# The out2 projection in two parts of its contraction, the first inside the last delta group and half of it in plain fp32

## What was changed

- The order of the gate tiles becomes bz 0 to 5, hg 0 to 7, bz 6 and 7, and they are spread over gaps 1 to 8 of the last delta group. They use three PSUM banks; the fourth (NEAR_BANK) holds the near scores, now made in four rounds of two heads in gaps 2 to 5. ScalarE copies each round to SBUF. The HGRN outputs follow in gap 6, one sum for the norms of the HGRN heads and of the six delta heads that are already done in gap 7, and their gated norms in gap 8.
- out2 is cut in its contraction. Its first 14 blocks (EARLY_K), those of the 8 HGRN heads and the first 6 delta heads, are 16 tiles in gaps 9 to 18 of the last delta group. Even tiles are mixed as before; odd ones are plain, with the fp32 weights as landed and the fp32 heads.
- The last 2 blocks, those of the last two delta heads, follow the group: two loads of 1 MB (kind late), each with 8 output tiles by 2 blocks, with the weights as the stationary operand and 64 short matmuls in all. Their sums (x and its remainder as separate columns) are added to x3 from PSUM by VectorE.
- The norms after the last group handle 64 columns (two heads) instead of 256.
- The bytes loaded are the same.

```diff
--- before.py
+++ after.py
@@ -61,6 +61,7 @@
 LATE_AT = {KT * (n + 1) // (LATE_ADA + 1): 3 * KT - LATE_ADA + n for n in range(LATE_ADA)}
 H_PARTS = [19, 21, 27]
 FIRST_ADA = [i for k in range(KT) for i in (k, KT + k)]
+EARLY_K = KT - 2
 IN2 = {"hq": 0, "hf": 8, "hi": 16, "hg": 24, "bq": 32, "bk": 36, "bv": 40, "bz": 48}
@@ -118,11 +119,13 @@
         delta_tiles(g + 1)
         for h in heads:
             hgrn_tiles(h)
-    for tag in ("hg", "bz"):
-        for h in range(HEADS):
+    for tag, heads in (("bz", range(0, 6)), ("hg", range(HEADS)), ("bz", range(6, 8))):
+        for h in heads:
             add(tag, h, "in2", IN2[tag] + h, "own")
     for j in range(KT):
-        add("out2", j, "out2", j, "mixed")
+        add("out2", j, "out2", j, "plain" if j % 2 else "mixed")
+    for i in range(2):
+        add("late2", i, "out2", i, "late")
     for j in range(KT):
         add("query", j, "query", j, "mixed" if j < KT // 2 else "plain")
     return t
@@ -133,7 +136,8 @@
 NO = {(tag, i): n for n, (tag, i, _, _, _) in enumerate(TILES)}
 STATIONARY = [kind in ("full", "turned") for *_, kind in TILES]
 SUMMED = [kind == "summed" for *_, kind in TILES]
-FOLDED = [kind not in ("full", "summed") for *_, kind in TILES]
+FOLDED = [kind not in ("full", "summed", "late") for *_, kind in TILES]
+BLOCKS = [EARLY_K if tag == "out2" else KT for tag, *_ in TILES]
 FOLD_NO = [sum(FOLDED[:n]) for n in range(NT + 1)]
 PLAIN = [kind == "plain" for *_, kind in TILES]
 SPLIT_NO = [n - sum(PLAIN[:n]) for n in range(NT + 1)]
@@ -157,25 +161,41 @@
 GAPS = 19
-NEAR_GAPS = {6: range(0, 3), 7: range(3, 4), 8: range(4, 7), 9: range(7, 8)}
-OUT_GAPS = {12: range(0, 4), 13: range(4, 8)}
 GAP_WEIGHT = [10, 4] + [2, 3] * 6 + [2, 2, 2, 2]
-LAST_GAPS = 6
+OWN_WEIGHT = [5, 3, 2.5, 2.5, 2.5, 2, 2, 2]
+OUT_WEIGHT = [1, 2, 2, 2, 2, 2, 2, 1.5, 1.5]
+ROUND_GAPS = range(2, 2 + HEADS // 2)
+NEAR_BANK = 3
+BANK = [n % BANKS if n < NO["bz", 0] or n >= NO["late2", 0] else n % (BANKS - 1) for n in range(NT)]
+FREED = [max((m for m in range(n) if BANK[m] == BANK[n]), default=None) for n in range(NT)]
+SIX = 6 * OWN
+
+
+def spread(first, last, gap, weight, begun):
+
+    units = [(n, k) for n in range(first, last) for k in range(BLOCKS[n])]
+    cost = np.cumsum([3.0 if STATIONARY[n] else 2.0 if PLAIN[n] else 1.2 for n, _ in units])
+    upto = np.cumsum(weight)
+    if begun:
+        cost = cost[KT:] - cost[KT - 1]
+    at = list(gap + np.searchsorted(upto * cost[-1], (cost - 1) * upto[-1], side="right"))
+    return list(zip(units, [0] * KT + at if begun else at))
+
+
 FILL = []
 for _g in range(GROUPS):
-    _first = NO["bq" if _g == 0 else "bk", _g + 1] if _g + 1 < GROUPS else NO["hg", 0]
-    _last = NO["bk", _g + 2] if _g + 2 < GROUPS else NO["hg", 0] if _g + 1 < GROUPS else NO["out2", 0]
-    _units = [(n, k) for n in range(_first, _last) for k in range(KT)]
-    _cost = np.cumsum([3.0 if STATIONARY[n] else 1.2 for n, _ in _units])
-    _upto = np.cumsum(GAP_WEIGHT if _g < GROUPS - 1 else GAP_WEIGHT[:LAST_GAPS - 1])
-    _cost = _cost[KT:] - _cost[KT - 1]
-    _gap = [0] * KT + list(1 + np.searchsorted(_upto * _cost[-1], (_cost - 1) * _upto[-1], side="right"))
-    FILL.append([[u for u, at in zip(_units, _gap) if at == s] for s in range(GAPS)])
+    if _g + 1 < GROUPS:
+        _units = spread(NO["bq" if _g == 0 else "bk", _g + 1], NO["bk", _g + 2] if _g + 2 < GROUPS else NO["bz", 0],
+                        1, GAP_WEIGHT, True)
+    else:
+        _units = (spread(NO["bz", 0], NO["out2", 0], 1, OWN_WEIGHT, True)
+                  + spread(NO["out2", 0], NO["late2", 0], 9, OUT_WEIGHT, False))
+    FILL.append([[u for u, at in _units if at == s] for s in range(GAPS)])
 def tiles_ended(g, s):
-    return [n for n, k in FILL[g][s] if k == KT - 1]
+    return [n for n, k in FILL[g][s] if k == BLOCKS[n] - 1]
 def early(n):
...
-        MIX = cube(MGHI + 1088, KT, OWN)
-        dO, dz, hq, hg = (cube(MGHI + 1600 + n * T, HEADS, OWN) for n in range(4))
-        att0, att1 = cube(MGHI + 2624, HEADS, OWN), cube(MGHI + 2880, HEADS, OWN)
-        osq, orms = words(MGHI + 3136, T), words(MGHI + 3392, T)
...
@@ -449,10 +470,15 @@
                 if BEFORE[n] is not None:
                     sp.wait_ge(tile_done, BEFORE[n] + 1)
                 elif n >= LATE:
-                    sp.wait_ge(*{RAW: (near_in, 1), RAW + 1: (near_att, 1), RAW + 2: (ho_ready, len(OUT_GAPS)),
-                                 RAW + 3: (mix_done, 2)}[SLOT[n]])
-                _, _, w, chunk, _ = TILES[n]
-                sp.dma_start(raw[SLOT[n]], a["w_" + w][chunk]).then_inc(landed[SLOT[n]], 16)
+                    sp.wait_ge(*{RAW: (near_in, 1), RAW + 1: (ho_ready, 1), RAW + 2: (ho_ready, 1),
+                                 RAW + 3: (mix_done, 1)}[SLOT[n]])
+                _, _, w, chunk, kind = TILES[n]
+                if kind == "late":
+                    dst = raw[SLOT[n]].rearrange("p (j k) c -> p j k c", j=HEADS)
+                    src = a["w_out2"][HEADS * chunk:HEADS * (chunk + 1), :, EARLY_K:KT, :].rearrange("j p k c -> p j k c")
+                else:
+                    dst, src = raw[SLOT[n]][:, 0:BLOCKS[n], :], a["w_" + w][chunk][:, 0:BLOCKS[n], :]
+                sp.dma_start(dst, src).then_inc(landed[SLOT[n]], 16)
             for n in range(NT):
                 if n == NO["out", 3]:
...
@@ -507,7 +532,7 @@
                 if ahead is not None and k % ahead[1] == 0:
                     pe.wait_ge(ahead[0], k // ahead[1] + 1)
-                first, last = k == 0, k == KT - 1
+                first, last = k == 0, k == BLOCKS[n] - 1
                 wh, wl = w_hi[f][:, k, :], w_lo[s][:, k, :]
                 if PLAIN[n]:
                     m = operand.shape[2]
...
@@ -676,6 +701,8 @@
             hh = (h2_hi, h2_pair)
             def operand_of(n):
+                if TILES[n][0] == "out2":
+                    return MIX if PLAIN[n] else mixed
                 return hh if STATIONARY[n] else own_parts
             tile("bk", 0, hh, ahead=(h2_split, 4))
@@ -696,47 +723,52 @@
             tile("bk", 1, hh)
             pe.wait_ge(gates_done, 2)
-            def near_grams(heads):
-
-                pe.wait_ge(near_x, 1)
-                pe.wait_ge(tile_evac, NO["out2", 0])
-                for hd in heads:
-                    at = slice(hd * OWN, (hd + 1) * OWN)
-                    later = slice(T + hd * OWN, T + (hd + 1) * OWN)
-                    mm(banks[0][:, at], k8[:, hd, 0:P], hX6[:, NEAR, hd, :], start=True, stop=True)
-                    mm(banks[0][0:OWN0 - P, later], k8[:, hd, P:OWN0], hX6[:, NEAR, hd, :], start=True, stop=True)
+            def near_grams(r):
+
+                if r == 0:
+                    last = max(n for n in range(NO["bz", 0]) if BANK[n] == NEAR_BANK)
+                    pe.wait_ge(near_x, 1)
+                    pe.wait_ge(tile_evac, last + 1)
+                    pe.wait_ge(joined, JOIN_NO[last + 1])
+                else:
+                    pe.wait_ge(near_copied, r)
+                for hd in (2 * r, 2 * r + 1):
+                    bank = banks[NEAR_BANK][:, hd % 2 * T:(hd % 2 + 1) * T]
+                    mm(bank[:, 0:OWN], k8[:, hd, 0:P], hX6[:, NEAR, hd, :], start=True, stop=True)
+                    mm(bank[0:OWN0 - P, OWN:2 * OWN], k8[:, hd, P:OWN0], hX6[:, NEAR, hd, :], start=True, stop=True)
                     for l in range(NEAR + 1):
                         x, y = (hX6[:, l, hd, :],) * 2 if l < NEAR else (k8[:, hd, OWN0:T], hq[:, hd, :])
-                        o = banks[1 + l // 2][OWN0 - P:P, l % 2 * T + hd * OWN:l % 2 * T + (hd + 1) * OWN]
-                        ins = mm(o, x, y, start=True, stop=True)
+                        ins = mm(bank[OWN0 - P:P, (2 + l) * OWN:(3 + l) * OWN], x, y, start=True, stop=True)
                 ins.then_inc(near_gram, 1)
-            def hgrn_outputs(heads):
-                pe.wait_ge(near_copied, 1)
+            def hgrn_outputs():
+
+                pe.wait_ge(near_copied, len(ROUND_GAPS))
                 pe.wait_ge(near_att, 1)
-                for hd in heads:
-                    o = banks[0][:, hd * OWN:(hd + 1) * OWN]
-                    mm(o, hv[:, hd, 0, :], att0[:, hd, :], start=True, stop=False)
-                    ins = mm(o, hv[:, hd, 1, :], att1[:, hd, :], start=False, stop=True)
+                for hd in range(HEADS):
+                    o = banks[NEAR_BANK][:, hd * OWN:(hd + 1) * OWN]
+                    mm(o, hv[:, hd, 0, :], near[:, hd, 0, :], start=True, stop=False)
+                    ins = mm(o, hv[:, hd, 1, :], near[:, hd, 1, :], start=False, stop=True)
                 ins.then_inc(ho_ready, 1)
-            def head_sums(n, bank):
+            def head_sums(n, dst, src):
+
                 pe.wait_ge(osq_ready, n)
-                mm(banks[bank][:, 0:T], ones[:, :], osq, start=True, stop=True).then_inc(oss_ready, 1)
+                mm(dst, ones[:, :], src, start=True, stop=True).then_inc(oss_ready, 1)
             def gap(g, s):
```

(245 more changed lines are left out.)

## What the kernel has to compute

```python
def second_block(x, ...):                      # x is first_block's output, (1, 256, 2048)
    xn = _rmsnorm(h, attn_norm_g)
    proj = xn @ w_in
    a_q, a_f, a_i, a_g, b_q, b_k, b_v, b_z, b_b, b_a = split(proj)     # widths 1024 x4, 512 x2, 1024 x2, 8, 8
    o_a = _hgrn2(a_q, a_f, a_i, lb)                                    # 8 heads of 128
    o_a = _gated_rmsnorm(o_a, a_g, hgrn_norm_g)                        # rms over a head, times g, times silu(a_g)
    gq, gk, gv = split(_causal_conv_silu(concat([b_q, b_k, b_v]), gdn_conv_w))
    o_b = _gated_delta(_l2norm(gq), _l2norm(gk), gv, sigmoid(b_b), g)  # 8 heads of 128
    o_b = _gated_rmsnorm(o_b, b_z, gdn_norm_g)
    mix = concat([o_a.reshape(b, s, 1024), o_b.reshape(b, s, 1024)])   # 2048 = 16 blocks of 128
    h = h + mix @ w_out                                                # w_out is out2 in the kernel
    hn = _rmsnorm(h, ffn_norm_g)
    h = h + _peer(hn, peer_w_query, peer_sub_keys, peer_u, peer_v)     # queries, top 16, gathered expert rows
    return _rmsnorm(h, final_norm_g)
```

## The kernel as it stood

| | us |
|---|---|
| median of 3 runs (lowest to highest) | 2086.13 (2084.83 to 2100.32) |
| the profiled execution: its time | 2086.31 |
| its span on the slowest core (core 5) | 2084.5 |
| busy: TensorE / VectorE / ScalarE | 1817.5 / 1400.1 / 945.5 |
| chain that ended last: PE / DVE / DMA / ACT / POOL | 73% / 10% / 6% / 4% / 4% |

### Profiler output for the unedited kernel

One profiled execution on the slowest core, in us unless ns is written; L12 is line 12 of the kernel. 1 busy time (PEld: TensorE's weight loads), 2 busy tenths in 40 slices (PEclk: granted clock), 3 DMA queues, 4 the chain that ended last, 5 costly groups with the idle time before them and its releaser, 6 DMA issues.

```text
span 2084.5 us, 28754 instructions; the slowest of 8 cores (2073.8 to 2084.5 us)
## 1 busy us (share of the span) xinstructions
PE 1817.5 (87%) x12198; PEld 1586.4 (76%) x12198; DVE 1400.1 (67%) x1614; ACT 945.5 (45%) x1192; POOL 159.1 (8%) x113
## 2 busy tenths in 40 slices
PE   6999999999999999999999999978998978883003
PEld 5778888888888888888888888867898868883000
DVE  3667888866555566666657776676576676768786
ACT  4444443444444455555554344545656464640010
POOL 3000000000000000000000000000000000006771
PEclk9999999999999999999999999989999998897556
DMA  9975666655555444444445666533334256799997
GB/s 307 311 247 201 240 220 225 222 207 188 190 182 182 182 162 167 177 162 173 170 162 203 213 228 225 185 121 123 141 142 166 106 204 213 230 313 331 336 344 272
DMA packets 60576, 436.20 MB, mean 209 GB/s; under 512 B 6944, under 2 KB 7584, under 8 KB 7840
## 3 DMA queue, kind: packets, MB, share of 16 engines
q1 hardware_dynamic: 50256, 364.40, 49.4%
q0 software_dynamic: 9216, 67.11, 9.4%
q10 hardware_dynamic: 976, 2.85, 0.5%
HBM read 434.07 MB, written 0.26 MB: 208 GB/s over the span
## 4 chain that ended last, share of the span: by engine, by line
PE 73%; DVE 10%; DMA 6%; ACT 4%; POOL 4%; issue 2%; SPq 0%; POOLq 0%; ACTq 0%; DVEq 0%
PE bank L518 39%; PE bank L522 20%; DVE w_lo L1400 3%; POOL slots L2058 3%; PE bank L514 2%; ACT w_hi L920 2%; PE bank L527 2%; DMA slabs<-in_peer_v,slabs 2%; DMA slots<-in_peer_u,slabs 1%; PE bank L526 1%; DMA slots<-in_w_ada 1%; POOL slabs L2058 1%; PE bank L785 1%; PE bank L521 1%; DMA slabs<-in_w_query 1%
## 5 line engine op out<-in xcount | busy, mean ns | idle before, releaser
L518 PE MATMUL bank<-h_pair,w_hi 128*128 128x512 f32 x2880 | 1036.4, 403 | 20.6 <-DVE w_lo L1400 11.1
L1400 DVE TENSOR_TENSOR w_lo<-slots,w_hi 128x2048 fp32r<-128x2048 f32 x295 | 674.7, 2291 | 291.0 <-ACT w_hi L920 288.8
L522 PE MATMUL bank<-h_pair,w_lo 128*128 128x256 f32 x3008 | 847.5, 282 | 0.0
L518 PEld LDWEIGHTS bank<-h_pair,w_hi 128*128 128x128 f32 x2880 | 546.3, 190 | 156.3 <-issue 18.0
L920 ACT ACTIVATE w_hi<-slots 128x2048 fp32r<-128x2048 f32 x295 | 563.0, 1908 | 34.6 <-DMA slots<-in_w_ada 20.2
L522 PEld LDWEIGHTS bank<-h_pair,w_lo 128*128 128x128 f32 x3008 | 573.5, 191 | 0.3
L929 ACT ACTIVATE slabs<-bank,par 128x256 f32<-128x256 f32 x144 | 68.2, 474 | 367.2 <-PE bank L522 367.0
L518 PE MATMUL bank<-branch_pair,w_hi 128*128 128x512 f32 x512 | 182.0, 398 | 0.0
L1378 DVE TENSOR_TENSOR slabs<-slabs,bank 128x256 f32<-128x256 f32 x188 | 78.8, 419 | 153.1 <-ACT slabs L929 152.7
L890 PE MATMUL bank<-masks,ones 128*128 128x512 f32 x20 | 11.7, 714 | 162.9 <-DVE slabs L1989 162.9
L522 PE MATMUL bank<-branch_pair,w_lo 128*128 128x256 f32 x512 | 143.6, 281 | 0.0
(11 more groups left out here) (383 smaller groups left out, 2190.0 us busy)
## 6 DMA issues: line engine op xcount, KB each, us to landing
slots<-in_w_in SPq DMA_DIRECT2D x216, 1024.0 KB, 5.9
slots<-in_w_ada SPq DMA_DIRECT2D x48, 1024.0 KB, 8.4
slots<-in_w_out SPq DMA_DIRECT2D x26, 1024.0 KB, 6.4
slots<-in_w_pb SPq DMA_DIRECT2D x16, 1024.0 KB, 5.8
slots<-in_w_pa SPq DMA_DIRECT2D x16, 1024.0 KB, 6.6
slots<-in_w_query SPq DMA_DIRECT2D x10, 1024.0 KB, 16.6
slabs<-in_w_out SPq DMA_DIRECT2D x6, 1024.0 KB, 8.2
slabs<-in_w_query SPq DMA_DIRECT2D x6, 1024.0 KB, 15.9
```

What stands on the lines that cost most here:

```text
L518: mm(bank.rearrange("p (a t) -> p a t", a=2), wh, both[:, :, k, :], start=first, stop=False)
L522: ins = mm(bank[:, 0:T], wl, hi[:, k, :], start=False, stop=last)
L1400: v.tensor_tensor(w_lo[s][:, :, :], raw[s], w_hi[m % HI][:, :, :].bitcast(F32), ALU.subtract).then_inc(split, 1)
```

## Expected

TensorE was taken to set the end: 37 us removed behind the last delta group, 33 us added within it, so -4 us and 2081 us, range 2068 to 2097 us.

## Measured

Slower: a run takes 0.76% more time than it did.

The changed kernel took 2103.88 us in the median (2087.62 us for the kernel before, beside it): a ratio of 1.0076, 95% interval 1.0047 to 1.0104. It is slower by some 16 us, outside the predicted range.

A forecast was written before the change was run, and what follows sets the result against it.

The forecast's parts named there:

- The last delta group was to grow by 33 us: Last delta group: moved out2 work partly fills TensorE idle time at a higher clock; 33 us longer most likely.
- pessimistic end: Last delta group: 49 us longer if the present share of idle time stays.
- The TensorE work of out2: Moved out2 tiles in the last delta group: eight mixed, eight plain and their folds, some 45 us.
- The three PSUM banks: Last delta group: in the slower case, three banks and in-order waits for the early norms hold TensorE up; not sized separately.
- The work left behind the group: Between last delta group and query tiles: norms, 64 short matmuls, sums and split of x3, 15 us; removes 37 us.
- The norms and the sum of x3: Behind the last delta group: norms of 64 columns about 4 us, sums and split of x3 about 4 us.
- The late matmuls were put at 7 us: Behind the last delta group: 64 short matmuls, 7 us, estimated from 0.113 us for a pass.
- The plain tiles were counted as 8 us more than mixed ones: Last delta group: in the slower case, plain out2 tiles cost 8 us more TensorE time than mixed ones.
- Loads were not to bind: Out2 stretch: DMA, 0.95 busy there before, gets its loads earlier and should not bound.
- a shift of the query tiles was to shift the end: Query tiles onward: the final gathers start when query scores are there, so the end shifts with the query tiles.
- The 27 us given for a perfect fill: Last delta group: only 27 us longer if out2 work fills the idle time perfectly.
- slower case: Last delta group: costlier plain tiles, bank and norm waits and a low clock make it 49 us longer; kernel 2098 us.

## Afterwards

### Why the prediction was wrong

The change made the kernel 16 us slower (ratio 1.0076, interval 1.0047 to 1.0104), where 4 us faster was forecast. The main cause is TensorE work that the change added to a path on which TensorE was already the limit. Eight plain tiles (raw fp32 weights, so longer matmuls) are one part: with all out2 tiles rounded as before, kind mixed, the changed kernel took 2095.17 us instead of 2103.88. The 64 late matmuls, those of the last two blocks of out2 behind the last delta group, are the other: with them left out it took 2094.19 us. With both taken out it took 2085.46 us, the time of the kernel before (ratio 0.9985, interval 0.9960 to 1.0011).

Of the 20 us between forecast and result, some 15 lie in the last delta group and 5 behind it.

- **The last delta group was to grow by 33 us, since the moved part of out2 would fill idle time and a fuller engine gets a higher clock.** This is the step that failed most. In the median of the cores the copy of the last heads came 47.9 us later (558.4 instead of 510.5 us after the first block's merge), near the 49 us that the prediction named as its pessimistic end. The TensorE work of out2 was sized well: 45 us were forecast, and eight tiles of 3.29 us, eight of 1.82 and sixteen folds of 0.34 make 46. What failed is what was taken off it. TensorE's busy time in the group went from 85.6 to 130.6 us, so nearly the whole work came on top, and its idle time went from 18.7 to 20.4 us, so none was filled. out2 can't start before the first norms, at 1774.9 us on core 3, and the idle time lies ahead of that: four waits for the low parts of gate tiles' weights make 12.3 us, and the wait for the split of the first heads 4.3. Behind it there was nothing to fill (28.1 of 32.2 us busy in the later part of the group before). The clock of the later part did rise, from 0.74 to 0.97, but the part ahead ran at 0.80 to 0.83 on core 3, where 0.87 was seen before on core 5. The three PSUM banks, which the prediction named as a risk, show almost no cost: of waits of TensorE for a bank to be emptied, the traces of the eight cores have one of 0.7 us, on core 6.
- **The work left behind the group was put at 15 us, so that 37 of 52 us would go.** This failed in one term. It took 21.1 us from the copy of the last heads to the first query matmul, so 31.7 us went. The norms and the sum of x3 were sized about right, at 4 us each: the last matmul on the heads is done at 1832.5 us on core 3, the late ones start at 1836.4, and from their end the query starts 3.5 us later. The late matmuls were put at 7 us and took 13.9, at a granted clock of 0.50 in every microsecond of them. The 7 us, 0.11 us for each, holds about for the clock at 1.00: with TensorE kept busy ahead of them, some 27 passed in 3.3 us, 0.12 us each, and the others at 0.50 took 0.217 us each. The Trainium skill, "TensorE: Matmul & The Clock Gate", Part 1: The HAM clock gate, describes two levels and a clock that follows how busy TensorE has recently been. The two levels are what this trace shows. That TensorE is busy in the profile's sense was not enough here: with four long matmuls put ahead of the late ones the clock still fell, and TensorE was then busy for 8.06 of 8.10 us.
- **The plain tiles were counted as 8 us more than mixed ones, and named as a risk.** That is too little already by the prediction's own figures: it set a plain tile without its fold (3.2 us) against a mixed one with it (2.1 us), and with both folds it is 11 us. Measured, from the first norms to the last ones, the group with all tiles mixed was 12 us shorter. Rounding eight more tiles delayed the first heads by 2.6 us, and 9.4 us reached the query projection. The same tiles made plain in the kernel before cost it 0.43% (interval 0.28 to 0.58). What VectorE and ScalarE save with plain tiles was worth those 2.6 us ahead of the first norms and nothing behind them, where with all tiles mixed TensorE was still busy 45.35 of 45.60 us.
- **Loads were not to bind, and a shift of the query tiles was to shift the end.** Both held. The split of the query projection's operand came 16.1 us later, the end 15.4 us later. The wait for a load inside out2 had little to give: in the kernel before TensorE was busy for 40.2 of the 42.6 us of out2, with one wait of 1.4 us.
- **Out2 in the group, by itself.** With all tiles mixed and no late matmuls, the last heads were split 40.0 us later than before (556.2 against 516.2 us after the first block's merge) and the query projection's operand 5.8 us after that instead of 46.4: 40.6 us gone, 40.0 us come back. TensorE was busy for 121.9 us in that group and idle for 23.7, against 85.6 and 18.7 before. Moving a stage into another one's gaps moved its time with it.

The time stayed within 1% of the kernel before, as was held most likely, but not by that reasoning: the gain from idle time is absent. The 27 us given for a perfect fill don't come out of its rows either: 45 us less 14.6 us of idle time and 5 us for the clock are 25. Its slower case, 2098 us, lay just above its own range (2097), and the measured time lies above both, since the 7 us that the late matmuls took beyond their estimate were in neither.

What stays open: why the late matmuls lost the clock. With TensorE kept busy ahead of them it fell after 3.3 to 4.3 us on all eight cores when half of the out2 tiles were plain, and after 5.9 to 6.2 us on six cores and 2.9 us on two when all were mixed. Open as well is how much of the group's growth comes from the lower clock ahead of the first norms.

### What to carry to other kernels

Before moving a stage into the gaps of another, count the idle time of the engine that does the work, in the part of the stretch where the moved work may run by its own dependences: 15.6 us of idle time in the group looked like room, but only about 4 of them lay in its later part, where out2 could run. A cheaper preparation on engines that are waiting (raw weights, no rounding) is no gain when it lengthens the matmuls of the engine that is not. And price a tail of short matmuls that comes behind a wait at the half clock, from rows at that clock: here 0.217 us each instead of 0.12.

### What was not expected of the hardware

- 64 matmuls of 128 x 128 weights and 64 or 32 columns took 13.9 us, 0.217 us each, at a granted clock of 0.50, with no gap between them. In the query tiles behind them, after an idle stretch of 3.5 us, the clock was back at 1.00 after 3.7 to 6.5 us.
- The same run of matmuls, entered at 1.00, fell to 0.50 after 2.9 to 6.2 us of unbroken work, by core and kernel. A stretch in which the profile shows TensorE fully busy can lose the clock.
- The same matmuls with the same idle time took 92.3 us on four cores and 97.3 us on two in one execution, at mean granted clocks of 0.87 and 0.82 to 0.83.
